# A hybrid attention and state-space layer: loads, stores and weight splitting rearranged at the border between two stages

## The edit

The tables, the first decay rows and the initial state are loaded in attention step 6, the cache stores and the first scan features are issued at the head of the last refill, and the decay rows of tile 1 ahead of weight blocks 1 to 3. The eighth weight block has a buffer of its own (`y_sq`). High and low parts of the scan weights are written by column halves, first half 0 of all eight blocks and then half 1; the rest of tile 1's VectorE work (`inter`, `update`, `skipped` of group 1) stands among the low parts, and TensorE does `core(1, 1, 1)` and `products(2)` ahead of `run(0, ., 0, 0)`. ScalarE waits for the thirteenth low part before it goes into step 1.

```diff
+            def store_caches():
+                sp.wait_ge(S["v_ready"], TILES + 1)
+                sp.dma_start(io.new_v_prompt.rearrange("t h d -> t (h d)"), v_win[:, 0, 1, :])\
+                    .then_inc(S["stored_cache"], 16)
+                sp.wait_ge(S["k_rows_ready"], 2)
+                sp.dma_start(io.new_k_prompt, k_rows[:, :, :]).then_inc(S["stored_cache"], 16)
+
+            def load_scan_tables():
+                sp.wait_ge(S["w_lo_ready"], 4)
+                sp.dma_start(arena(io, "s_tables"), io.dt_tables[:, 0:4 * (TILES + 1) * NH])\
+                    .then_inc(io.sems["s_tables_in"], 16)
+                sp.dma_start(arena(io, "s_acs_b", "h n", h=NH), io.acs_dram[:, 0:P].partition_broadcast(P))\
+                    .then_inc(io.sems["s_acs_in"], 16)
+                sp.dma_start(arena(io, "s_xde", "k n", k=KT), io.state_ssm.rearrange("(k p) n -> p k n", p=P))\
+                    .then_inc(io.sems["s_first_state"], 16)
+
+            def load_first_features():
+                sp.wait_ge(S["at_ready"], NKV * TILES)
+                sp.dma_start(arena(io, "s_feat0", "t n", t=20)[:, KT:20, :],
+                             io.proj[T_XBC + KT:T_DT, :, 0:P].rearrange("t p n -> p t n"))\
+                    .then_inc(io.sems["s_feat_in0"], 16)
+
             def refill(m, r):
                 slot = r % 2
+                if is_at(m, TILES):
+                    store_caches()
+                    load_first_features()
                 if is_at(m, 0):
                     sp.wait_ge(S["v_ready"], 1)
 ...
                     sp.dma_start(gate[0][:, :, PAIR:WIDE], feature_rows(T_GA, KT, SEQ, SAMPLE)).then_inc(g_in[0], 16)
+                if is_at(m, 6):
+                    load_scan_tables()
                 if is_at(m, 2):
                     load_w(sp, 2)
 ...
-            sp.wait_ge(S["w_lo_ready"], 4)
-            sp.wait_ge(S["at_ready"], NKV * TILES)
-            later = io.proj[T_XBC + KT:T_DT, :, 0:P].rearrange("t p n -> p t n")
-            sp.dma_start(arena(io, "s_feat0", "t n", t=20)[:, KT:20, :], later).then_inc(io.sems["s_feat_in0"], 16)
-            sp.dma_start(arena(io, "s_tables"), io.dt_tables[:, 0:4 * (TILES + 1) * NH])\
-                .then_inc(io.sems["s_tables_in"], 16)
-            sp.dma_start(arena(io, "s_acs_b", "h n", h=NH), io.acs_dram[:, 0:P].partition_broadcast(P))\
-                .then_inc(io.sems["s_acs_in"], 16)
-            sp.dma_start(arena(io, "s_xde", "k n", k=KT), io.state_ssm.rearrange("(k p) n -> p k n", p=P))\
-                .then_inc(io.sems["s_first_state"], 16)
             sp.wait_ge(S["at_ready"], NKV * (TILES + 1))
             sp.dma_start(arena(io, "s_feat0", "t n", t=20)[:, 0:KT, :],
 ...
-            sp.wait_ge(S["v_ready"], TILES + 1)
-            sp.dma_start(io.new_v_prompt.rearrange("t h d -> t (h d)"), v_win[:, 0, 1, :])\
-                .then_inc(S["stored_cache"], 16)
-            sp.wait_ge(S["k_rows_ready"], 2)
-            sp.dma_start(io.new_k_prompt, k_rows[:, :, :]).then_inc(S["stored_cache"], 16)
 ...
         raw = [arena(io, "s_w_raw"), branch[:, :, :].rearrange("p k n -> p (k n)")]
-        raw += [gate_t[:, i, :, :].rearrange("p k n -> p (k n)") for i in (1, 0)] + [rows[:, i, :] for i in range(3)]
+        raw += [gate_t[:, i, :, :].rearrange("p k n -> p (k n)") for i in (1, 0)]
+        raw += [y_sq] + [rows[:, i, :] for i in range(3)]
         RAWS = len(raw)
         tables = arena(io, "s_tables", "i m h", i=4, m=NTT)
 ...
             sp.wait_ge(T["scores"], NKV * (TILES + 1))
             sp.wait_ge(T["qt_ready"], TILES + 1)
             sp.wait_ge(T["k_win_ready"], TILES + 1)
-            load_w(0)
             sp.wait_ge(T["stored_cache"], 16 * 4)
             sp.wait_ge(T["pv_ready"], NKV * (TILES + 1))
             sp.wait_ge(T["ko_ready"], 2)
             load_feat(1, 1)
+            load_w(0)
+            io.tail.store_part(TILES + 1, 1, 0)
+            load_acs(1)
             sp.wait_ge(io.branch_out[0][0], io.branch_out[0][1])
             for q in range(1, 4):
                 load_w(q)
-            io.tail.store_part(TILES + 1, 1, 0)
-            load_acs(1)
             io.tail.store_part(TILES + 1, 1, 1)
             io.tail.store_part(TILES + 2, 2, 0)
             load_feat(2, 0)
+            load_acs(2)
+            sp.wait_ge(S["ysum_ready"], 1)
+            load_w(4)
             io.tail.store_part(TILES + 2, 2, 1)
-            load_acs(2)
             sp.wait_ge(io.branch_out[1][0], io.branch_out[1][1])
-            for q in range(4, KT):
+            for q in range(5, KT):
                 load_w(q)
-            sp.wait_ge(S["w_lo_ready"], 4)
+            sp.wait_ge(S["w_lo_ready"], KT + 4)
             load_g(0, 0)
-            sp.wait_ge(S["w_lo_ready"], KT)
+            sp.wait_ge(S["w_lo_ready"], 2 * KT)
 ...
+            def squared(m, g):
+                t = TokenTile(m)
+                v = yg[:, g * GF:(g + 1) * GF].rearrange("p (k n) -> p k n", k=GT)[:, :, 0:t.n]
+                act.wait_ge(S["yg_ready"], 2 * m + g + 1)
                 after(act, S["ysum_ready"], m)
                 act.activation(y_sq[:, g * GF:(g + 1) * GF].rearrange("p (k n) -> p k n", k=GT)[:, :, 0:t.n], v,
                                ACT.Square).then_inc(S["ysq_ready"], 1)
 ...
@@ -2364,12 +2382,23 @@
                 rows_of_gb(1, 1)
                 first_decays(1, 1, 1)
                 decays_into(1, 1)
+                act.wait_ge(io.branch_out[0][0], io.branch_out[0][1])
+                squared(0, 0)
+                squared(0, 1)
                 act.wait_ge(T["proj_done"], 32)
-                act.wait_ge(io.branch_out[0][0], io.branch_out[0][1])
-                high(0, 0, 0)
-                high(0, 0, 1)
+                for q in range(4):
+                    high_w(q, 0)
+                high_part(0, 0, 0)
+                high_part(0, 0, 1)
+                for q in range(4, KT):
+                    high_w(q, 0)
                 for q in range(KT):
-                    high_w(q)
+                    high_w(q, 1)
+                act.wait_ge(S["w_lo_ready"], KT + 5)
+
+            def high(m, slot, g):
+                high_part(m, slot, g)
+                squared(m, g)
 
             def step(m, slot):
 ...
@@ -2532,13 +2562,21 @@
                 times_dt(1, 1, 0)
                 masked(1, 1)
                 mixed(1, 1, 0)
-                io.tail.branches(TILES + 2, 2, 1)
                 times_dt(1, 1, 1)
                 mixed(1, 1, 1)
                 square_sums(0)
+                io.tail.branches(TILES + 2, 2, 1)
                 first_group(1, 1)
+                means(0)
                 for q in range(KT):
-                    low_w(q)
+                    low_w(q, 0)
+                inter(1, 1, 1)
+                update(1, 1)
+                for q in range(4):
+                    low_w(q, 1)
+                skipped(1, 1, 1)
+                for q in range(4, KT):
+                    low_w(q, 1)
 
             def step(m, slot):
                 if isinstance(m, int) and m == 0:
 ...
                     gate_out(m - 2, slot, 0)
-                means(m - 1)
-                inter(m, slot, 1)
-                update(m, 1)
-                skipped(m, slot, 1)
+                if has_prev(m, 2):
+                    means(m - 1)
+                    inter(m, slot, 1)
+                    update(m, 1)
+                    skipped(m, slot, 1)
                 if has_next(m):
                     times_dt(m + 1, 1 - slot, 0)
                     masked(m + 1, 1 - slot)
 ...
             pe.wait_ge(T["k_rows_ready"], 2)
-            pe.wait_ge(T["at_ready"], NKV * (TILES + 1))
             for i in range(2):
+                if i == 1:
+                    pe.wait_ge(T["at_ready"], NKV * (TILES + 1))
                 for k in range(4):
                     mm = pe.transpose((st_ps, i_ps)[i][:, k * P:(k + 1) * P],
                                       xde[:, (4 * i + k) * P:(4 * i + k + 1) * P], ident)
 ...
                 pe.wait_ge(S["ylo_ready"], 2 * m + g + 1)
-                if isinstance(m, int) and m == 0 and h == 0:
-                    pe.wait_ge(S["w_lo_ready"], 4 * g + 4)
+                if isinstance(m, int) and m == 0:
+                    pe.wait_ge(S["w_lo_ready"], KT * h + 4 * g + 4)
                     pe.wait_ge(T["branch_ready"], 32)
                 if g == 0:
                     after(pe, S["first_part"], 2 * m + h)
 ...
                 if has_prev(m, 2):
                     turn_out(m - 2, slot, 0)
-                prev(run, 0, 0)
+                if has_prev(m, 2):
+                    prev(run, 0, 0)
                 if has_prev(m):
                     squares(m - 1)
                 core(m, slot, 1)
                 if has_next(m):
                     products(m + 1, 1 - slot)
+                if isinstance(m, int) and m == 1:
+                    prev(run, 0, 0)
                 if has_next(m):
                     x_rows(m + 1, 1 - slot, 0)
```

(23 more changed lines are left out.)

## What the kernel has to compute

```python
xbc, z, dt, ga, gb = ...                       # all from rmsnorm(x) @ w_in
o_a = (attn * silu(z_a)) @ w_o_attn            # 1024 x 1024
for chunk of 64 tokens:                        # the scan, 16 heads x 64, state 128
    y = (C B^T * decay) @ (x * dt) + C @ state * exp(acs)
    state = state * exp(acs_end) + B^T @ (x * dt * decay_end)
y = (y + d_skip * x) * silu(z_b)
o_b = rmsnorm_by_2_groups(y, ssd_norm_w) @ w_o_ssd     # 1024 x 1024
merged = sigmoid(ga) * o_a + sigmoid(gb) * o_b
x = x + merged @ w_out
new_k, new_v = the last 128 rows of keys and values
```

## Baseline

| what | value |
|---|---|
| median of 3 runs | 2108.87 us (2108.71 to 2109.85) |
| profiled execution, its own time | 2110.69 us |
| span of its trace | 2109.0 us |
| TensorE matmul busy | 2026.1 us (96%) |
| VectorE busy | 1615.2 us (77%) |
| ScalarE busy | 1147.9 us (54%) |
| GpSimd busy | 454.9 us (22%) |
| moved by DMA | 315.10 MB, mean 149 GB/s |

### One profiled run, no edit

The page is one execution under the profiler, slowest core; times in us unless marked ns, Lnnn a source line. Parts: engine busy times, 40 slices in busy tenths (PEclk is TensorE's granted clock), DMA queues, the critical chain, the costliest instruction groups (busy, mean ns, idle before and its releaser), DMA issues. The chain is left out here.

```text
span 2109.0 us, 38737 instructions
## 1 busy us (share of the span) xinstructions
PE 2026.1 (96%) x13385; PEld 1874.8 (89%) x13385; DVE 1615.2 (77%) x2831; ACT 1147.9 (54%) x2464; POOL 454.9 (22%) x457
## 2 busy tenths in 40 slices
PE   5999999999999999999999969999988999998999
PEld 3999999999999999999999958999976878876887
DVE  6778886797888778898986566565548889895774
ACT  6346655564666556447665465555547565643220
POOL 1000000000000000027000033444435777772000
PEclk8999999999999999999999969999998999999999
DMA  6344443343344433433454376565466666656442
GB/s 126 109 136 149 149 143 121 135 136 120 125 149 149 142 118 133 136 108 119 152 177 153 114 179 170 145 162 148 137 194 178 179 195 199 189 172 235 142 167 85
DMA packets 361935, 315.10 MB, mean 149 GB/s; under 512 B 75937, under 2 KB 323905, under 8 KB 361761
## 3 DMA queue, kind: packets, MB, share of 16 engines
q1 hardware_dynamic: 359665, 312.00, 48.6%
q10 hardware_dynamic: 2112, 1.05, 0.2%
HBM read 223.20 MB, written 89.93 MB: 148 GB/s over the span
## 5 line engine op out<-in xcount | busy, mean ns | idle before, releaser
L1103 PE MATMUL x_ps<-hh,wh 128*128 128x352 f32 x1008 | 328.6, 326 | 7.2 <-DVE hl L859 5.5
L1105 PE MATMUL x_ps<-hh,wl 128*128 128x352 f32 x1008 | 324.7, 322 | 0.0
L1104 PE MATMUL x_ps<-hl,wh 128*128 128x352 f32 x1008 | 324.3, 322 | 0.0
L586 ACT ACTIVATE wh<-w_raw 128x512 fp32r<-128x512 f32 x336 | 210.2, 627 | 141.1 <-PE z_ps L1105 80.9
L835 DVE TENSOR_TENSOR wl<-ws,wh 128x512 fp32r<-128x512 f32 x252 | 171.3, 688 | 105.2 <-ACT wh L586 104.9
L835 DVE TENSOR_TENSOR wl<-w_raw,wh 128x512 fp32r<-128x512 f32 x336 | 229.6, 684 | 5.1 <-ACT wh L586 0.2
L615 ACT ACTIVATE arena<-x_ps 128x352 f32<-128x352 f32 x252 | 116.9, 464 | 208.5 <-PE x_ps L1105 208.3
L1103 PE MATMUL z_ps<-hh,wh 128*128 128x352 f32 x672 | 219.2, 326 | 1.2 <-DVE hl L859 1.2
L1105 PE MATMUL z_ps<-hh,wl 128*128 128x352 f32 x672 | 215.7, 321 | 0.0
L1104 PE MATMUL z_ps<-hl,wh 128*128 128x352 f32 x672 | 215.4, 321 | 0.0
L1103 PEld LDWEIGHTS x_ps<-hh,wh 128*128 128x128 f32 x1008 | 190.0, 188 | 17.7 <-issue 17.7
(11 more groups left out here) (300 smaller groups left out, 5401.5 us busy)
## 6 DMA issues: line engine op xcount, KB each, us to landing
w_raw<-in_w_in_dram SPq DMA_DIRECT2D x84, 1024.0 KB, 5.2
proj<-row SPq DMA_DIRECT2D x84, 704.0 KB, 3.2
arena<-acs_dram SPq DMA_DIRECT2D x16, 1024.0 KB
s_feat<-proj SPq DMA_DIRECT2D x8, 1280.0 KB, 9.6
arena<-proj SPq DMA_DIRECT2D x7, 1280.0 KB, 8.3
arena<-proj SPq DMA_DIRECT2D x17, 512.0 KB, 4.0
a_gate<-proj SPq DMA_DIRECT2D x8, 1024.0 KB, 8.1
branch_rows<-a_gate SPq DMA_DIRECT2D x64, 128.0 KB, 4.7
```

The lines of the kernel that those rows point to most:

```text
L586: act.activation(wh[:, j], left(n, j), ACT.Copy).then_inc(whi_ready, 1)
L1103: pe.matmul(out, wh[:, j, k], hh[:, j, k], start=first and k == 0, stop=False, skip_group_check=more)
L1104: pe.matmul(out, wh[:, j, k], hl[:, j, k], start=False, stop=False, skip_group_check=more)
L1105: mm = pe.matmul(out, wl[:, j, k], hh[:, j, k], start=False, stop=k == 3, skip_group_check=more)
```

## Forecast, written ahead of the run

TensorE sets the time at the border, with at most some 20 us to win. A 0 to 3 us gain up to the third run against 2 us lost at half clock meant nearly the same time: 2108.2 us, range 2102.5 to 2111.5.

## Timing with the edit

About level: a run takes 0.16% more time than it did.

The changed kernel takes 2112.22 us, median of 20 runs (2110.43 to 2116.16), against 2109.1 us for the kernel before (20 runs, 2106.99 to 2112.35). The ratio is 1.0016, with a 95% interval of 1.0009 to 1.0023: about 3 us slower. The profiled execution took 2111.47 us, its trace spans 2109.8 us. Busy times hardly moved (TensorE 2026.6 us, VectorE 1613.4, ScalarE 1149.2, GpSimd 453.0), so the difference is in waiting and in the clock.

What follows compares the result with a forecast made beforehand.

Steps and rivals of the forecast that it cites:

- likeliest outcome: Whole kernel: time within 0.2% of the kernel before, chance 0.66; faster 0.27, slower 0.07.
- The loads: Border: early table and state loads and cache stores bring TensorE and VectorE 4.5 to 6 us earlier to the weights.
- TensorE's first wait: Border, until the initial state is loaded: 5.6 us cut to about 3 us by early table and state loads.
- wait for the first `xdt`: TensorE at the border, behind the cache stores: 2.7 us cut to about 1 us by issuing them early.
- That most of it would not reach the end: Third run, column half 1: still needs the bank first_part empties, so idle time moves behind the second run.
- The size of the gain up to the third run: Border: first_part at 1601 to 1604, third run between 1601.5 and 1604.5; 0 to 3 us gained.
- The start: VectorE's low parts of the scan weights begin at 1580 us instead of 1585.06.
- The low parts themselves: VectorE from 1580: 13 halves at about 0.65 us plus 3.1 us of tile 1's work; last blocks late, 1591 to 1594.
- The clock: TensorE idle behind the second run falls to half clock: 4 us at half clock, 2 us lost.
- The strongest way to a faster end: Low parts go quicker than counted, ScalarE is released at 1587, some 6 us reach the end: 2103.

Runs made afterwards that it cites:

- the wait moved: Changed kernel with ScalarE's wait for the thirteenth low part directly ahead of tile 1's first square instead of the decays of tile 2; 2108.87 us, ratio 1.0003.
- the decays early: Changed kernel with that wait moved and the decays of tile 2 ahead of the high parts of blocks 4 to 7; 2104.54 us, ratio 0.9978.
- `y_hi` first: Changed kernel with ScalarE writing both y_hi of tile 0 ahead of the high parts of weight blocks 0 to 3, not behind; 2110.69 us, ratio 1.0013.
- the weight part alone: Changed kernel with loads, cache stores and first features issued as in the kernel before, scan weights as changed; 2116.43 us, ratio 1.0033.

## Looking back

### Why the prediction was wrong

It foretold 2108.2 us, within 2102.5 and 2111.5. The changed kernel takes 2112.22 us, 3 us more than the kernel before. Its likeliest outcome, within 0.2% of the time before, is the one that came (the loss is 0.16%), but the time lies above the range.

**Main cause.** The change has two parts of opposite sign. The earlier loads and stores alone win 5 us (2103.03 us, ratio 0.9977). The new order of the scan weights loses 7 us alone (2116.43 us, ratio 1.0033) and 8 to 9 us on top of the loads, because it puts the decays of tile 2 later in ScalarE's order: they start 1593.83 - 1530.14 = 63.7 us after the last attention output, where with the loads alone they start 1585.21 - 1529.77 = 55.4 us after it. Of these 8.3 us, 5.0 are the pass over column half 1 of all eight weight blocks (1586.06 to 1591.06), which begins only when the last block has arrived; 2.8 are the wait for the thirteenth low part; the rest is that the last block's half 0 is done 0.5 us later. Behind the decays stands `first_part`, the instruction of ScalarE that empties the output bank which TensorE's third run (tile 0 by column half 1) needs. With the loads alone the third run started 68.5 us after the last attention output, 3.2 us behind the start of `first_part`; now it starts at 74.4 us, 0.8 us behind it, and held by it. These 5.9 us, and 2.5 us more at half clock behind them, are what the new order costs on the way to tile 2. With the wait moved the kernel took 2108.87 us; with the wait moved and the halves filled into ScalarE's idle time, 2104.63 us; with the wait moved and the decays themselves moved ahead of the last four blocks, 2104.54 us.

**The loads: right.** Expected was an arrival at the weights 4.5 to 6 us earlier. TensorE's first wait became 3.9 us (about 3 expected), its wait for the first `xdt` 0.9 us (about 1 expected). With the loads alone the low parts begin 4.7 us earlier, counted from the last attention output, and 5 us reach the end.

**That most of it would not reach the end: right, and for the stated reason.** The forecast named the third run, the bank that ScalarE's `first_part` empties, the decays of tile 2 in front of it, and the wait for the thirteenth low part. It held. As the Trainium skill's page "PSUM — Partial Sum Buffer" (section "Engine vs sequencer instructions") puts it, the queue of ScalarE is strict FIFO; the trace agrees: the first run had ended at 1589.7 and the last low part at 1595.8, and `first_part` still came only at 1603.73, right behind what stands ahead of it.

**The size of the gain up to the third run: the step that failed.** The forecast let the low parts begin at 1580 and added thirteen of them at 0.65 us and 3.1 us of tile 1's work: ScalarE released between 1591 and 1594, the third run between 1601.5 and 1604.5, 0 to 3 us won. The trace has the late ends of both ranges, 1593.83 and 1604.54, and since attention ended 0.8 us earlier in it, the third run is 74.40 us behind the last attention output, where it was 73.48: 0.9 us lost, nothing won. Two terms were too small.

- The start. GpSimd waits 6.63 us for `y_hi`, the high part of the scan's output, which ScalarE now writes behind four high parts of the weights. So GpSimd's decay of the state comes late, and VectorE idles 4.53 us ahead of the low parts. They begin 3.9 us earlier after the last attention output (54.12 to 50.24 us) and not 4.5 to 6. With `y_hi` given first they begin 5.55 us earlier, and tile 2 comes 1.5 us forward in the trace.
- The low parts themselves. From the first to ScalarE's release it took 13.45 us, where the forecast's terms add up to 11.6. The first four took 4.4 us instead of 2.6. The first was put at 0.65 us and took 1.70, beside GpSimd's instruction; the fifth took 0.74, with GpSimd idle. No run tests this term by itself. The Trainium skill's page "SBUF — State Buffer" (section "SBUF: two separate sides") says that VectorE with two inputs in SBUF, beside a GpSimd instruction that reads SBUF, contends with it for a port pair as for an exclusive lock. The trace agrees: the first low part, issued 0.12 us behind GpSimd's instruction of 1.26 us, took 0.96 us longer than the fifth.

**The clock: right in kind, a little small, and not put into the sum.** The prediction said that TensorE would idle behind the second run and lose about 2 us at half clock. From the third run's start to tile 2's `core` it takes 1612.77 - 1604.54 = 8.23 us now and took 1610.11 - 1604.42 = 5.69 us before: 2.54 us. Together with the 0.9 us this is the 3.5 us of the traces. A gain of 0 to 3 us against a loss of 2 us is 1 us faster to 2 us slower, 2108.1 to 2111.1 us from the 2109.1 us of the kernel before; the forecast of 2108.2 us stands at the fast end of its own sum. With the measured terms in place of its own the sum is 2109.1 + 0.9 + 2.5 = 2112.5 us.

**The strongest way to a faster end**, a ScalarE released at 1587, did not come about in this kernel. It came in the experiments, when the wait and the pass over half 1 were taken from in front of the decays (they then started 55.9 us after the last attention output, and not 63.7): 2104.6 us.

### What to carry to other kernels

Splitting a preparation so that its first half is ready early helps only if the consumer's next need isn't queued behind the second half on the same engine. Follow every engine's own order past the new code to the next thing that a buffer waits for, and put a wait directly in front of the instruction that needs it. When a change has several parts, time each alone: here a gain of 5 us and a loss of 8 us showed as a loss of 3.

### What the runs showed of the hardware

- The clock's loss was paid at each idle stretch. The granted clock fell to 0.50 behind both of them in the changed kernel (1580 to 1585 us and 1600 to 1610 us). After about 11 us of near idleness 12 matmuls of 512 columns had a spacing of 0.43 us at clock 0.50, and then 0.23 us. In the kernel with the halves filled into ScalarE's idle time, where TensorE waits only 3.5 us ahead of the third run, the stretch from there to tile 2 took 6.9 us instead of 8.23, and 5.68 with the loads alone, where TensorE had been busy: here even the short wait left 1.2 us of the loss.
- An instruction of VectorE that started while GpSimd was at work took longer: 1.70 us against 0.74 us for the low part of a 128x512 half block.
- Times of one kernel drift by some us from run to run (the kernel before spans 2104.71 to 2112.35 over all runs), more than most effects here. The border's length between two instructions of one trace agrees with the ratio within 0.8 us for the whole change, the loads alone, the wait moved, the decays early, `y_hi` first and the weight part alone. For the halves filled in it says 5.25 us less than before where the ratio says 3.6, which its interval (1.7 to 5.5 us) allows.
